# Expert stage: 128 of 512 tokens read their experts' rows instead of going through the dense products

**Profile.** The page is one execution under the profiler, slowest core; times in us unless marked ns, Lnnn a source line. Parts: engine busy times, 40 slices in busy tenths (PEclk is TensorE's granted clock), DMA queues, the critical chain, the costliest instruction groups (busy, mean ns, idle before and its releaser), DMA issues.

```text
span 5116.2 us, 69128 instructions
## 1 busy us (share of the span) xinstructions
PE 4718.9 (92%) x25326; PEld 2328.9 (46%) x25326; DVE 2219.8 (43%) x4357; ACT 2553.0 (50%) x3559; POOL 1674.4 (33%) x781
## 2 busy tenths in 40 slices
PE   3889999989989979997899999989988999999999
PEld 2444444544444434443444444544434454454544
DVE  4554222444144225334310222543997890680860
ACT  2457444567444437544574443654544345445443
POOL 1134332044333334431244333003432234334333
PEclk9889999999989989998999988889999999999999
DMA  3246221046222226321132222002322222223223
GB/s 139 87 170 241 96 84 54 1 148 222 99 85 70 78 78 235 140 79 37 54 103 97 90 83 83 26 9 83 99 79 67 71 86 99 93 88 101 88 86 102
DMA packets 123755, 489.48 MB, mean 96 GB/s; under 512 B 13744, under 2 KB 13872, under 8 KB 120096
## 3 DMA queue, kind: packets, MB, share of 16 engines
q1 hardware_dynamic: 123264, 484.11, 27.5%
q0 software_dynamic: 288, 2.57, 0.1%
HBM read 484.53 MB, written 2.10 MB: 95 GB/s over the span
## 4 chain that ended last, share of the span: by engine, by line
PE 67%; issue 14%; DVE 12%; POOL 3%; ACT 2%; DMA 1%; DVEq 0%; SPq 0%; POOLq 0%; ACTq 0%
PE ps L619 18%; PE ps L620 18%; PE ps L621 18%; POOL halves L482 2%; PE ps L670 2%; DVE same L2324 1%; PE ps L1133 1%; DVE rows L2229 1%; DVE rows L2320 1%; PE ps L805 1%; PE ps L815 1%; DVE rows L2228 1%; PE ps L626 1%; PE ps L628 1%; PE ps L627 1%
## 5 line engine op out<-in xcount | busy, mean ns | idle before, releaser
L482 POOL TENSOR_TENSOR halves<-ring,halves 128x1024 f16<-128x1024 f32 x719 | 1604.2, 2232 | 3346.0 <-ACT halves L1222 3345.7
L619 PE MATMUL ps<-h,halves 128*128 128x512 f16 x2912 | 1120.5, 385 | 41.2 <-DVE h L1842 20.3
L620 PE MATMUL ps<-h,halves 128*128 128x512 f16 x2912 | 1120.0, 385 | 0.0
L621 PE MATMUL ps<-h,halves 128*128 128x512 f16 x2912 | 1117.6, 384 | 0.0
L619 PE MATMUL ps<-rows,halves 128*128 128x512 f16 (+1 forms) x2544 | 967.4, 380 | 71.7 <-DVE rows L1801 44.3
L1219 ACT ACTIVATE ring<-ring 128x1024 f32<-128x1024 f32 x719 | 754.0, 1049 | 434.1 <-DMA ring<-wstream 433.7
L620 PE MATMUL ps<-rows,halves 128*128 128x512 f16 (+1 forms) x2544 | 966.2, 380 | 0.0
L621 PE MATMUL ps<-rows,halves 128*128 128x512 f16 (+1 forms) x2544 | 965.6, 380 | 0.0
L1222 ACT ACTIVATE halves<-ring 128x1024 f16<-128x1024 f32 x719 | 759.8, 1057 | 22.8
L619 PEld LDWEIGHTS ps<-h,halves 128*128 128x128 f16 x2912 | 287.8, 99 | 408.9 <-issue 65.2
L621 PEld LDWEIGHTS ps<-h,halves 128*128 128x128 f16 x2912 | 288.3, 99 | 354.6 <-issue 18.9
(11 more groups left out here) (245 smaller groups left out, 4920.8 us busy)
## 6 DMA issues: line engine op xcount, KB each, us to landing
ring<-wstream SPq DMA_DIRECT2D x719, 512.0 KB, 3.3
rows<-ada SPq DMA_DIRECT2D x96, 768.0 KB, 5.0
rows<-ada_first SPq DMA_DIRECT2D x24, 1024.0 KB, 5.6
x<-x_in POOLq DMA_DIRECT2D x1, 2048.0 KB, 13.4
out<-x SPq DMA_DIRECT2D x8, 256.0 KB, 4.5
rows<-phase_nsa SPq DMA_DIRECT2D x1, 1600.0 KB, 6.9
rows<-phase_ret SPq DMA_DIRECT2D x1, 1024.0 KB, 5.0
rows<-positions SPq DMA_DIRECT2D x3, 256.0 KB, 6.7
```

Of the source, the lines that this page charges most:

```text
L482: nc.gpsimd.tensor_tensor(halves[:, j % RING, 1, :], ring[:, j % RING, :], halves[:, j % RING, 0, :], ALU.subtract).then_inc(s_wlow, 1)
L619: nc.tensor.matmul(out_, high, act16[:, 0, :], start=first, stop=False)
L620: nc.tensor.matmul(out_, high, act16[:, 1, :], start=False, stop=False)
L621: return nc.tensor.matmul(out_, low, act16[:, 0, :], start=False, stop=last)
```

**Old kernel.**

| what | before |
|---|---|
| time, median of 3 | 5121.04 us |
| the profiled execution: time, span | 5118.37 us, 5116.2 us |
| mean granted TensorE clock | 0.944 |
| busy: PE, DVE, ACT, POOL | 4718.9, 2219.8, 2553.0, 1674.4 us |
| DMA q1: MB, share of 16 engines' span | 484.11 MB, 27.5% |
| one slot of weights, issue to landing | 3.3 us |
| key scores ready (ScalarE `L1611` begins) | 3577.35 us |
| the chosen experts ready (the turns at `L1169`) | 3813.33 us |
| gate work, first to last `spread` matmul | 3824.6 to 4941.3 us |
| VectorE `L2324`, median of one | 283 ns |
| VectorE `L2308`, median of one | 218 ns |

**Reference program.**

```python
def peer(hn, w_q, subkeys, u, v):
    ...
    q = (xt @ w_q).reshape(T, H, 2, PEER_QDIM // 2)
    s = jnp.einsum('thcd,cnd->thcn', q, subkeys).astype(jnp.float32)
    s1, i1 = lax.top_k(s[:, :, 0], K)
    s2, i2 = lax.top_k(s[:, :, 1], K)
    cand = (s1[..., :, None] + s2[..., None, :]).reshape(T, H, K * K)
    sc, ci = lax.top_k(cand, K)
    ...
    idx = e1 * PEER_NKEYS + e2
    g = jax.nn.softmax(sc, axis=-1)
    ...
        a = jnp.einsum('cd,chkd->chk', xc, u[ic])
        act = (jax.nn.gelu(a.astype(jnp.float32)) * gc).astype(xc.dtype)
        return jnp.einsum('chk,chkd->cd', act, v[ic])
```

**Modification.** Tokens 0 to 127 (`SPARSE`) leave the dense products, which keep 384 columns (`DENSE`), 24 blocks for a part. For those tokens, one on each partition, GpSimd issues 256 indirect DMAs, each fetching for every token one row of 1024 fp32 values (512 KB for the 128 tokens), 128 times from u and 128 times from v, into 6 buffers. VectorE takes one step for each: a multiply with a sum over the row for u, a multiply-add for v. The steps are dealt out over the stretches by `STEPS`. In the four gate stretches VectorE, no longer GpSimd, subtracts the low half of the weights. `U1_FIRST` goes from 8 to 12, and the dense inner loops are unrolled to 16 slots. The spread matmuls are dealt out between the dense ones. At the end TensorE turns the sparse sum back and VectorE adds it to `x`.

```diff
-BLOCKS = T // BLOCK
-U1_FIRST = 8
+
+SPARSE = 128
+FOLD = P // SPARSE
+DENSE = T - SPARSE
+BLOCKS = DENSE // BLOCK
+HALF = BLOCKS // 2
+U1_FIRST = 12
+
+STEPS = (10, 28, 56, 34, 60, 28, 40)
+LAST_STEPS = 24
+GATHERS = 6
...
+def due(step, steps, count):
+    return range(step * count // steps, (step + 1) * count // steps)
...
+        sparse_in = rows[:, 60:62, :].rearrange("p c t -> p (c t)")
+        gathered = [rows[:, at:at + 2, :].rearrange("p c t -> p (c t)") for at in (62, 58, 56, 54, 52, 50)[:GATHERS]]
...
+            first = n_slots - slots_of(stages[-1]) + 9 + E2_PART + U1_FIRST
+            lows(done, first + AHEAD)
+            step = 0
+            def gather(n):
+                if n == 0:
+                    pool.wait_ge(s_index, 1)
+                if n == 1:
+                    pool.wait_ge(s_chosen, TB)
+                if n >= GATHERS:
+                    pool.wait_ge(s_step, n - GATHERS + 1)
+                if n < 2 * SPARSE:
+                    table = u_rows if n < SPARSE else v_rows
+                    index = bass.IndirectOffsetOnAxis(ap=column(free_u32, n % SPARSE), axis=0)
+                    nc.gpsimd.indirect_dma_start(gathered[n % GATHERS], None, table, index)\
+                        .then_inc(s_rows[n % GATHERS], 16)
+            for n in range(GATHERS):
+                gather(n)
+            for stretch, count in enumerate(STEPS):
+                slots = E2_PART - U1_FIRST if stretch == 0 else E2_PART
+                own = stretch in (2, 4, 6)
+                if own:
+                    pool.wait_ge(s_wlow, first + AHEAD)
+                for s in range(slots):
+                    if own and first + s + AHEAD < n_slots:
+                        weights_low(first + s + AHEAD)
+                    for _ in due(s, LAST_STEPS if stretch == 6 else slots, count) if s < LAST_STEPS or stretch < 6 else ():
+                        gather(step + GATHERS)
+                        step += 1
+                first += slots
...
+                first_tiles()
+                for m in range(C):
+                    mm = nc.tensor.transpose(ps[0:SPARSE, 4 + m // 4, (m % 4) * P:(m % 4) * P + P], y[:, m, 0:SPARSE],
+                                             ident)
+                mm.then_inc(s_nat, 1)
+                linear([h16[:, k] for k in range(C)], 8, begun=2)
...
+                def up(i, j, t0, n0, after=lambda k: None):
+
+                    pe.wait_ge(s_evac, i * 16 + (t0 + j - LIN_BANKS + 1))
+                    pe.wait_ge(s_wlow, i * 16 + (n0 + j + 1))
                     for k in range(C):
-                        mm = split_tile(ps[:, (t0 + j) % LIN_BANKS, :], (n0 + j) % RING,
-                                        slice(k * P, k * P + P), h16[:, k], k == 0, k == C - 1)
-                    mm.then_inc(s_used, 1)
-
-                def down(i, j, part, n0):
+                        mm = split_tile(ps[:, (t0 + j) % LIN_BANKS, 0:DENSE], (n0 + j) % RING,
+                                        slice(k * P, k * P + P), h16[:, k, :, SPARSE:T], k == 0, k == C - 1)
+                        if k == C - 1:
+                            mm.then_inc(s_used, 1)
+                        after(k)
+
...
+                def down(i, j, part, n0, after=lambda k: None):
 
                     if j % 4 == 0:
 
-                        pe.wait_ge(s_x, i * 2 + (seen["x"] + 8 * part + j // 4 - 1))
-                    pe.wait_ge(s_wlow, i * 8 + (n0 + j + 1))
+                        pe.wait_ge(s_x, i * 4 + (seen["x"] + 8 * part + j // 4 - 1))
+                    pe.wait_ge(s_wlow, i * 16 + (n0 + j + 1))
                     for k in range(8):
-                        mm = split_tile(ps[:, 4 + j // 4, :].rearrange("p (b t) -> p b t", t=BLOCK), (n0 + j) % RING,
-                                        slice(k * P, k * P + P), acts16[:, E2_PART * (part % 2) + 8 * (j % 4) + k],
+                        mm = split_tile(ps[:, 4 + j // 4 % 2, 0:DENSE].rearrange("p (b t) -> p b t", t=BLOCK),
+                                        (n0 + j) % RING, slice(k * P, k * P + P),
+                                        acts16[:, E2_PART * (part % 2) + 8 * (j % 4) + k],
                                         j % 4 + k == 0, j % 4 == 3 and k == 7)
-                    mm.then_inc(s_used, 1)
-
-                def spread(i, j, part):
-
+                        if k == 7:
+                            mm.then_inc(s_used, 1)
+                        after(k)
...
+                def last_part(part):
+                    n0 = seen["slot"]
+                    pe.wait_ge(s_actl, BLOCKS * (part + 1) + 2)
+                    for j in range(E2_PART):
+                        down(j // 16, j % 16, part, n0)
+                        if j == LAST_STEPS + 1:
+                            pe.wait_ge(s_step, 2 * SPARSE)
+                            for m in range(C):
+                                at = m * SPARSE
+                                mm = nc.tensor.matmul(ps[:, 6 + at // T, at % T:at % T + SPARSE]
+                                                      .rearrange("p (a t) -> p a t", a=2),
+                                                      sparse_in[:, m * P:m * P + P], fold, start=True, stop=True)
+                            mm.then_inc(s_folded, 1)
...
+                rest = E2_PART - U1_FIRST
+                for j in range(rest):
+                    up(0, j, seen["tile"], seen["slot"], spread_after(0, j, 0, rest, 2 * BLOCKS))
...
+                link(nc.vector.scalar_tensor_tensor(out=pick[:, 10, :], in0=expert[0][:, 0, :], scalar=float(NKEY),
+                                                    in1=expert[1][:, 0, :], op0=ALU.mult, op1=ALU.add))
...
+                def weights_low(n):
+                    if seen["lows"] != n:
+                        dve.wait_ge(s_wlow, n)
+                    seen["lows"] = n + 1
+                    dve.wait_ge(s_whigh, n + 1)
+                    nc.vector.tensor_tensor(halves[:, n % RING, 1, :], ring[:, n % RING, :], halves[:, n % RING, 0, :],
+                                            ALU.subtract).then_inc(s_wlow, 1)
...
+                def sparse_step():
+                    n = seen["step"]
+                    k = n % SPARSE
+                    row = gathered[n % GATHERS]
+                    if n == SPARSE:
+                        dve.wait_ge(s_act, 1)
+                        mul(sums_s, acts_s, gates_s).then_inc(s_weight, 1)
+                        dve.wait_ge(s_weight, 1)
+                    dve.wait_ge(s_rows[n % GATHERS], 16 * (n // GATHERS + 1))
+                    if n < SPARSE:
+                        ins = nc.vector.tensor_tensor_reduce(out=row, in0=row, in1=sparse_in, scale=1.0, scalar=0.0,
+                                                             op0=ALU.mult, op1=ALU.add, accum_out=column(sums_s, k))
+                    else:
+                        dve.wait_ge(s_step, n)
+                        if k == 0:
+                            ins = nc.vector.tensor_scalar(sparse_in, row, column(sums_s, k), None, ALU.mult)
+                        else:
+                            ins = nc.vector.scalar_tensor_tensor(out=sparse_in, in0=row, scalar=column(sums_s, k),
+                                                                 in1=sparse_in, op0=ALU.mult, op1=ALU.add)
+                    ins.then_inc(s_step, 1)
+                    seen["step"] += 1
+                def with_gates(first, slots, part, steps, down=None):
+                    doubled(0, part)
+                    one_hots(0, part)
+                    one_hots(1, part)
+                    for s in range(slots):
+                        weights_low(first + s + AHEAD)
+                        for b in due(s, slots, 2 * BLOCKS):
+                            if b % 2 == 0 and b // 2 + 1 < BLOCKS:
+                                doubled(b // 2 + 1, part)
+                            if b % 2:
+                                gate(b // 2, part)
+                            if b + 2 < 2 * BLOCKS:
+                                one_hots(b + 2, part)
+                            if b % 2:
+                                low(b // 2, part)
+                        for _ in due(s, slots, steps):
+                            sparse_step()
+                        if down is not None and s % 4 == 3:
+                            add_down(s // 4, down, first)
+                at = seen["used"] + 9 + E2_PART + U1_FIRST
+                with_gates(at, E2_PART - U1_FIRST, 0, STEPS[0])
+                at += E2_PART - U1_FIRST
+                    with_gates(at, E2_PART, part, STEPS[2 * part - 1], part - 1)
+                    at += E2_PART
+                    if part < PARTS - 1:
+                        for _ in range(STEPS[2 * part]):
+                            sparse_step()
+                        at += E2_PART
+                for s in range(E2_PART):
+                    for _ in due(s, LAST_STEPS, STEPS[-1]) if s < LAST_STEPS else ():
```

(162 more changed lines are left out.)

56 lines of the change are left out of this document (21 added, 35 removed).

**Effect.** Faster: a run takes 3.0% less time than it did.

The changed kernel takes 4966.28 us (median of four runs, 4964.5 to 4969.5) against 5119.16 us beside it: a ratio of 0.9702, interval 0.9685 to 0.9719, 153 us less. The profiled execution has a span of 4963.4 us and a mean clock of 0.939. VectorE is now busy 2428.0 us (2219.8 before), TensorE 4390.5 (4718.9), GpSimd 1799.3 (1674.4).

What follows compares the result with a forecast made beforehand. VectorE was taken to bound the gate stretches, GpSimd those of u2 and u3: 3830 + 150 + 3 x 198 + 2 x 157 + 140 + 7 = 5035 us, 8 times in 10 between 4950 and 5170 us.

Steps and rivals of the forecast that it cites:

- The dense work sheds 330 us, and most of it will not reach the end: Dense products on TensorE: matmuls fall from 0.216 to 0.162 us at 384 columns, about 330 us less over 256 slots.
- Nothing is gained while the experts are chosen: Choice of experts: VectorE, busy 98.7 us of 100, sets the time, so nothing is gained before about 3825 us.
- The gate stretches become VectorE's, some 198 us each and 150 for the first: Stretches making gates: VectorE binds, about 195 us (198 in the sum) against 150 us of TensorE; the first costs 150.
- GpSimd's subtractions delay VectorE, and taking them away pays for VectorE doing them: Gate stretches: VectorE's waits behind GpSimd's subtractions go, but VectorE does these itself, 32 times some 1.2 us, 39 us.
- In the stretches of u2 and u3, which make no gates, GpSimd binds, about 155 us each (157 in the sum): Stretches of u2 and u3: GpSimd's 32 subtractions of 2.2 us plus 56 or 60 gathers bind; before 166 us.
- the forecast's second bound, 135 to 140 us of DMA work: Stretches of u2 and u3: 46 to 48 MB of DMA, beside GpSimd's work, need 135 to 140 us each.
- The last stretch takes 140 us: Last stretch of the expert stage, with 40 steps on rows before its end: 140 us.
- The way to the slower side, gather issues above 2 us: If issuing a gather holds GpSimd over 2 us, u2 and u3 need 200 us each; about 5160 us; slower 0.27.

**Why the prediction was right, and where its terms were off.**

The main cause of the 153 us: where gates are made, a quarter of the dense columns and of the gate batches is gone, and VectorE, the next in line, could keep up because GpSimd no longer subtracts beside it. The gate stretches got 130 us shorter. The three later ones had been bound by TensorE (busy 196 of 206 us for part 1, 188 of 191 for parts 2 and 3) and lost 77 us. The first, where TensorE was busy only 158 of 187 us and the engines waited for one another, lost 53, with 4 of its 24 slots now done before it. Both halves of the change are needed. With all 512 tokens dense and the rest of the change kept, the kernel took 5127.4 us (5114.0 with 8 slots of u1 ahead), as before. With the tokens moved but the subtractions left on GpSimd everywhere it took 5106.4 us. With both it took 4966.3.

- **The dense work sheds 330 us, and most of it will not reach the end.** Right. With the tokens dropped and no rows read, the kernel took 4795.3 us, 323 below before, at 0.162 us for a matmul of 384 columns. Reading the rows gave back 171 us of it.
- **Nothing is gained while the experts are chosen.** Right: the first gate matmul starts at 3822.9 us against 3824.6; TensorE's wait for the choice only changed in length.
- **The gate stretches become VectorE's, some 198 us each and 150 for the first.** The bound was right: VectorE is busy 167.5 of 169.9 us for part 2, TensorE 146. The size was the largest miss: 172, 170 and 168 us, and 134. The prices of the single instructions were right; the step that failed was taking the sum of their durations for the length of the stretch. VectorE's whole work for part 2 has durations of 198 us, but it is busy 178 us with it, within 181: an instruction of 0.68 us is followed by the next 0.60 us after its start, one of 1.22 us after 1.14, while those of 0.28 us don't overlap the next. A further 11 us of the 181 lie outside the stretch, 4 ahead of its first gate matmul and 7 behind its last. (The forecast also put the first stretch of before at about 197 us; within the bounds used here it took 187.4.)
- **GpSimd's subtractions delay VectorE, and taking them away pays for VectorE doing them.** Right, and larger than the forecast made of it. With the subtractions put back on GpSimd, the instructions that write the one-hots rose in their means: `L2455` from 688 to 1089 ns, `L2459` from 308 to 748 and `L2463` from 288 to 540. That is 258 us, against 141 us for VectorE's own 116 subtractions. What is delayed reads two operands from SBUF; the multiply of the gates into the activations, `L2474`, with one of its two in PSUM, stayed at 682 to 684 ns. The Trainium skill, "SBUF — State Buffer", section "Who interferes with whom", says that a VectorE instruction with two SBUF inputs contends with a GpSimd instruction that reads SBUF, and calls the port pair that they share an exclusive lock. These rows agree: `L2328` of before has a median of 291 ns and a longest of 2132, which is 1.84 us more and so within one subtraction (2.2 us). Not every pair collides: `L2484`, which subtracts the low halves of the activations with both inputs in SBUF, rose only from 685 to 742 ns.
- **In the stretches of u2 and u3, which make no gates, GpSimd binds, about 155 us each (157 in the sum).** The bound was right, the size 11 and 15 us below the measured 168 and 172 us, so that the dense saving vanished there (171 before). The term left 84 us for 58 gathers, 1.45 us each, though no row priced one; they took 1.42 and 1.34 us, so the price was not what failed. The term had nothing for the idle time between GpSimd's instructions, 0.16 to 0.30 us before most of them and 12.5 and 13.6 us in a stretch, nor for a late start: GpSimd begins its first subtraction 7 and 9 us into the stretch. When VectorE took these subtractions too and the gathers stayed, the two stretches fell to 131 and 136 us and the kernel to 4877.1 us. So it was GpSimd's time in order and not the transfers; but with GpSimd relieved the DMA share is 0.96 at 355 to 364 GB/s, so the forecast's second bound, 135 to 140 us of DMA work, was nearly the next one.
- **The last stretch takes 140 us.** It took 153, for the same reason as u2 and u3: GpSimd starts its first subtraction there 8.5 us late and its last ends 128 us into the stretch; TensorE waits 14 us for low halves. With the subtractions on VectorE it took about 135.
- **The way to the slower side, gather issues above 2 us.** It did not come: the mean is 1.45 us for rows of u and 1.37 for those of v, the longest 1.98.

In sum: 16 us less in the first gate stretch and 84 in the other three, 39 more in u2, u3 and v3, 7 less before them and 2 less at the end bring 5035 down to 4966 us, which is what was measured. The overlapping durations outweighed what was left out for GpSimd, and the gain came out at 153 us instead of the forecast 84. The two errors have opposite signs, 100 us too much for the gate stretches and 39 too little for the others, so the total missed by less than its largest term did: that part is luck.

**What to carry to other kernels.**

Moving work off the bounding engine gains only down to the engine next in line: price the neighbours stretch by stretch, by intervals between starts rather than by durations: on VectorE they were shorter than the durations, on GpSimd longer. Before giving GpSimd a new job, look at what VectorE has two SBUF operands for at that time; here a subtraction of 2.2 us on GpSimd cost VectorE 258 / 116 = 2.2 us, nearly twice the 1.2 us that VectorE needs to do it itself. Two halves of a change can each be worth next to nothing (0.2% by the medians) and be worth 3% together, so a part that shows no gain alone isn't yet shown to be useless.

**What the runs showed that was not expected.**

The issue of one gather of 128 rows takes GpSimd 0.93 to 1.98 us. Right behind a subtraction it took 1.76 us in most cases (57 of 85 took 1.7 or more) and 0.95 in the rest; right behind another gather the median is 1.07. What decides between the values is open. Rows of 4 KB gathered one for each partition, together with the plain stream of weights, ran at 355 to 364 GB/s. Bytes by busy time are the same for both queues there, 370 GB/s for the rows and 374 for the stream in u2 and 380 for both in u3, so scattered rows of this size cost the DMA engines no visible extra. With all tokens dense, 12 slots of u1 ahead of the choice instead of 8 made the kernel 13 us slower (5127.4 against 5114.0): the first gate stretch took 190.7 us for 20 slots and 180.8 for 24, at a granted TensorE clock of 0.95 and 1.00. The cause stays open, and so does the question which number is best with the tokens moved, which wasn't tried.
